# A fourth output unit held ahead of an expert loop, arrays laid over one another for it, unread products in the opening, and tokens picked with the selection as weights

**Profiler page.** One profiled execution on the slowest core, in us unless ns is written; L12 is line 12 of the kernel. 1 busy time (PEld: TensorE's weight loads), 2 busy tenths in 40 slices (PEclk: granted clock), 3 DMA queues, 4 the chain that ended last, 5 costly groups with the idle time before them and its releaser, 6 DMA issues.

```text
span 2265.7 us, 27252 instructions
## 1 busy us (share of the span) xinstructions
PE 2075.1 (92%) x9046; PEld 1166.8 (52%) x9047; DVE 992.3 (44%) x2276; ACT 554.7 (24%) x1028; POOL 511.8 (23%) x565
## 2 busy tenths in 40 slices
PE   8999899988777778787999999999999999999998
PEld 6867788733333333333878844444444444444443
DVE  4955556756666766754573322211121212211112
ACT  3626401312111212122234222221221211211122
POOL 0000000677777777775000000000000000000000
PEclk9999999999989898899999999999999999999999
DMA  8352296899999999998632676999999999999996
GB/s 316 112 222 99 101 381 258 327 410 410 410 410 410 409 409 410 410 409 343 269 142 95 250 320 254 421 428 429 428 428 429 428 429 428 428 429 428 428 428 273
DMA packets 111704, 784.35 MB, mean 346 GB/s; under 512 B 13056, under 2 KB 13312, under 8 KB 80160
## 3 DMA queue, kind: packets, MB, share of 16 engines
q1 hardware_dynamic: 37920, 515.18, 55.0%
q0 software_dynamic: 73728, 268.47, 29.9%
HBM read 782.55 MB, written 1.05 MB: 346 GB/s over the span
## 4 chain that ended last, share of the span: by engine, by line
PE 71%; POOL 9%; DMA 7%; issue 6%; DVE 4%; ACT 2%; POOLq 0%; DVEq 0%; ACTq 0%; SPq 0%
PE ps L811 59%; PE ps L970 9%; DMA ring<-in_peer_v,arena 7%; POOL ring L762 3%; POOL ring L764 3%; PE ps L1242 1%; POOL arena L764 1%; POOL arena L762 1%; DVE ring L1980 1%; ACT arena L1309 1%; PE ps L943 1%; DVE arena L1929 0%; ACT arena L1403 0%; PE ps L1272 0%; ACT L1419 0%
## 5 line engine op out<-in xcount | busy, mean ns | idle before, releaser
L811 PE MATMUL ps<-ring,arena 128*64 128x512 f32 (+2 forms) x3336 | 745.8, 588 | 28.6 <-issue 27.3
L811 PEld LDWEIGHTS ps<-ring,arena 128*64 128x64 f32 (+1 forms) x3336 | 259.4, 140 | 488.0 <-issue 486.2
L811 PE MATMUL ps<-arena,ring 128*128 128x256 f32 (+1 forms) x2272 | 489.9, 375 | 3.8 <-DVE arena L1723 3.2
L970 PE MATMUL ps<-ring,arena 128*128 128x512 f32 x768 | 385.1, 658 | 115.5 <-ACT arena L1309 115.5
L811 PEld LDWEIGHTS ps<-arena,ring 128*128 128x128 f32 x2272 | 420.4, 190 | 66.4 <-issue 7.1
L970 PEld LDWEIGHTS ps<-ring,arena 128*128 128x128 f32 x768 | 158.2, 211 | 337.8 <-issue 190.4
L1980 DVE CUSTOM_DVE_ANT_0 ring<-ring,ps 128x1024 f32<-128x1024 f32 x192 | 232.6, 1220 | 155.8 <-DMA ring<-in_peer_v,arena 155.1
L1638 ACT COPY arena<-ps 128x512 f32<-128x512 f32 (+1 forms) x165 | 89.1, 540 | 722.3 <-PE ps L811 666.1
L2294 DVE TENSOR_TENSOR arena<-ps,arena 128x512 f32<-128x512 f32 x66 | 45.7, 692 | 419.7 <-PE ps L1242 419.7
L811 PE MATMUL ps<-arena 128*128 128x128 f32 (+4 forms) x1502 | 214.4, 297 | 9.7 <-ACT arena L1293 6.1
L970 PE MATMUL ps<-arena 128*128 128x512 f32 (+2 forms) x608 | 201.4, 577 | 17.4 <-ACT arena L1309 15.7
(11 more groups left out here) (338 smaller groups left out, 1274.2 us busy)
## 6 DMA issues: line engine op xcount, KB each, us to landing
ring<-in_w_exp SPq DMA_DIRECT2D x189, 2048.0 KB, 15.9
ring<-in_w_in SPq DMA_DIRECT2D x24, 2048.0 KB, 8.6
ring<-in_w_ada SPq DMA_DIRECT2D x12, 2048.0 KB, 8.9
ring<-in_w_out SPq DMA_DIRECT2D x4, 2048.0 KB, 8.2
ring<-in_w_peer_q SPq DMA_DIRECT2D x4, 2048.0 KB, 10.7
arena<-in_w_exp SPq DMA_DIRECT2D x3, 2048.0 KB, 13.3
ring<-in_w_br_rnn SPq DMA_DIRECT2D x4, 1280.0 KB, 7.4
ring<-in_w_br_attn SPq DMA_DIRECT2D x2, 2048.0 KB, 14.0
```

What stands on the lines that cost most here:

```text
L811: return pe.matmul(o, l, r, start=start, stop=stop)
L970: return pe.matmul(o, l, r, start=start, stop=False, skip_group_check=True)
```

**Timings so far.**

| what | value |
|---|---|
| median of 3 runs | 2266.09 us (2263.09 to 2266.9) |
| the profiled execution, its own time | 2267.5 us |
| its span, first to last instruction | 2265.7 us |
| TensorE (PE) busy | 2075.1 us |
| VectorE (DVE) busy | 992.3 us |
| ScalarE (ACT) busy | 554.7 us |
| GpSimd (POOL) busy | 511.8 us |
| mean granted clock of TensorE | 0.972 |

**Computes.**

```
logits = h @ w_router + b_router                  # 256 x 32
top, idx = top_k(logits, 4); gates = softmax(top) # four experts a token
for each expert e, for the tokens that chose it:
    z = h @ w_exp_in[e] + b_exp_in[e]             # 1024 x 2048
    g, u = min(z[gate half], 7), clip(z[other half], -7, 7)
    a = g * sigmoid(1.702 * g) * (u + 1)
    y += gate * (a @ w_exp_out[e] + b_exp_out[e]) # 1024 x 1024
x = x + g2 * y ; out = rms_norm(x) * final_g
```

**Modification.** A fourth expert's unit 5 is held ahead; `RESERVED` becomes (8, 13, 18, 23). For its 2 MB the arrays of the expert stage are laid over one another (`g2_row` over `z_sb`, `before` over `u_act`, `slots4_i` over `sg_act`, `final_row` over `b2`), the token buffers shrink, and the arena grows by 1232 words. The row for `final_g` is loaded only after the last bias products.

The tokens of the next pass are gathered as rows: `sel` (128 x 64) is the weight, rows of h stream, 512 at a time, into the upper and lower 64 partitions of one bank. ScalarE copies that bank, and four transposes turn it. The jobs are now Zg, Zu, Tg, Tu, G, combine, X, S, D.

In the opening TensorE multiplies `ones` by `ident` 8 times before `ss1` and 12 times after it, into a bank that nobody reads.

```diff
-EXPERT_JOBS = (("Zg", 4), ("Zu", 5), ("Tg", 6), ("G0", 7), ("Tu", 4), ("G1", 5), ("S", 6), ("D", 7))
+EXPERT_JOBS = (("Zg", 4), ("Zu", 5), ("Tg", 6), ("Tu", 4), ("G", 7), ("X", 5), ("S", 6), ("D", 7))
-RESERVED = (9, 14, 19)
+RESERVED = (8, 13, 18, 23)
...
-        xg = carve("M", KD, P)
+        xg_rows = carve("M", 512)
...
+        xg = carve("M", 4, 2, NS)
+        sel = carve("M", TT, NS)
...
-        reserve = [carve("M", SLOT), carve("M", SLOT), x_and_h]
+        reserve = [carve("M", SLOT) for _ in range(3)] + [arena[:, x_at:x_at + SLOT]]
...
-            for j, job in enumerate((("wo", 3), ("g2r", 1), ("h3r", 3))):
+            for j, job in enumerate((("wo", 3), ("wo", 3), ("g2r", 1), ("h3r", 3))):
                 B.filled(sp, *job)
                 sp.dma_start(reserve[j], a["w_exp"][RESERVED[j], 5]).then_inc(s_reserve[j], 16)
             sp.wait_ge(s_slots, 1)
+            sp.wait_ge(s_bsum, 1)
             sp.dma_start(final_row, a["final_g"].partition_broadcast(P)).then_inc(s_row, 16)
...
+            def busy(n):
+                for _ in range(n):
+                    mm(ps[:, N_BANKS - 1, 0:P], ones, ident, True, True)
+
+            busy(8)
...
+                    if kind == "ss1":
+                        busy(12)
...
-            def gather(b, half):
+            def gather_rows(b):
+
+                for t in range(TT):
+                    for half in range(2):
+                        last = mm(ps[half * NS:(half + 1) * NS, b, :], sel[:, t, :],
+                                  h3_rows[:, t, half * 512:(half + 1) * 512], t == 0, t == TT - 1)
+                return last
+
+            def turn_rows(b):
 
                 for j in range(4):
-                    c = 4 * half + j
-                    for t in range(TT):
-                        last = mm(ps[:, b, j * P:(j + 1) * P], h3_rows[:, t, c * P:(c + 1) * P], sel[:, t, :],
-                                  t == 0, t == TT - 1)
+                    last = pe.transpose(ps[:, b, j * P:(j + 1) * P], xg_rows[:, j * P:(j + 1) * P], ident)
                 return last
...
                 turn(q, 0, "Tg")
+                turn(q, 1, "Tu")
                 pe.wait_ge(s_sel, q + 2)
-                X.claim(pe, q, "G0")
-                filled_by(gather(EXPERT_BANK["G0"], 0), "G0")
-                turn(q, 1, "Tu")
-                X.claim(pe, q, "G1")
-                filled_by(gather(EXPERT_BANK["G1"], 1), "G1")
+                X.claim(pe, q, "G")
+                filled_by(gather_rows(EXPERT_BANK["G"]), "G")
                 combine(q)
+                pe.wait_ge(s_xr_rows, q + 2)
+                X.claim(pe, q, "X")
+                filled_by(turn_rows(EXPERT_BANK["X"]), "X")
...
-                tokens(0, "G0")
-                tokens(1, "G1")
+                copy_out("G", xg_rows, ps[:, EXPERT_BANK["G"], :], s_xr_rows)
+                copy_out("X", xg.rearrange("p j h s -> p (j h s)"), ps[:, EXPERT_BANK["X"], :], s_xg)
...
-                numbers = slots4[:, bass.ds(part * P, P)]
+                numbers = slots4[:, bass.ds(part * P, P if gated else NS)]
```

More of the change, by code:

```diff
@@ L341, in build_program @@
         ring = ctx.enter_context(nc.sbuf_tensor("ring", [P, 6 * SLOT], F32))
-        arena_words = 27400
+        arena_words = 28632
         arena = ctx.enter_context(nc.sbuf_tensor("arena", [P, arena_words], F32))
@@ L479, in build_program @@
         b2 = carve("K", D)
+        final_row = b2
         at["M"] = at["fixed"]
         h3_rows = carve("M", TT, D)
-        xg = carve("M", KD, P)
+        xg_rows = carve("M", 512)
+        hm = carve("M", 4, P)
         z_sb = carve("M", 2, 512)
+        g2_row = z_sb.rearrange("p a b -> p (a b)")
         g2_halves = carve("M", 512)
-        final_row = carve("M", D)
-        sel = carve("M", TT, P)
+        xg = carve("M", 4, 2, NS)
+        sel = carve("M", TT, NS)
         selg = carve("M", TT, P)
-        hm = carve("M", 4, P)
+        slot_of, gate_rows, picked = (carve("M", TT, E) for _ in range(3))
+        n_pass = carve("M", 4, E)
+        hit = carve("M", 2, E)
+        of_pass = carve("M", 2, P)
+        assert at["M"] == at["fixed"] + 6 * D
         yg = carve("M", 512)
         g_act, u_act, sg_act = carve("M", 4, P), carve("M", 4, P), carve("M", 4, P)
+        before = u_act[:, 0, :]
+        slots4_i = sg_act.rearrange("p a b -> p (a b)")
         bias_now = carve("M", 2 * KD)
         selgT = carve("M", T)
-        g2_row = carve("M", D)
-        slot_of = carve("M", TT, E)
-        before = carve("M", P)
         slots4 = carve("M", 4 * P)
-        slots4_i = carve("M", 4 * P)
-        n_pass = carve("M", 4, E)
         table = carve("M", 2, E)
         pass_i, pass_no = carve("M", 2), carve("M", 2)
-        hit = carve("M", 2, E)
         logits = carve("M", E + 4)
@@ L516, in build_program @@
         g2_diag = carve("B", KD, P)
-        assert at["B"] <= kept and at["M"] + 2 * SLOT <= kept, (at["B"], at["M"], kept)
-        x_and_h = arena[:, x_at:x_at + SLOT]
-        reserve = [carve("M", SLOT), carve("M", SLOT), x_and_h]
+        assert at["B"] <= kept and at["M"] + 3 * SLOT <= kept, (at["B"], at["M"], kept)
+        reserve = [carve("M", SLOT) for _ in range(3)] + [arena[:, x_at:x_at + SLOT]]
         y_rows = ring[:, 0:TT * D].rearrange("p (a b) -> p a b", b=D)
@@ L636, in build_program @@
         s_selgT = sem("gated_selection_transposed")
+        s_bsum = sem("output_biases_summed")
+        s_xr_rows = sem("expert_token_rows_copied")
         s_xg = sem("expert_tokens_ready")
@@ L1056, in _ @@
                     for half in range(2):
-                        add(ps[:, 2 * i + half, :], gT[:, i * P:(i + 1) * P], b2[:, half * 512:(half + 1) * 512])
+                        last = add(ps[:, 2 * i + half, :], gT[:, i * P:(i + 1) * P],
+                                   b2[:, half * 512:(half + 1) * 512])
+                    if i == TT - 1:
+                        last.then_inc(s_bsum, 1)
                 if job not in B.place:
@@ L1191, in _ @@
                 elif kind == "xg":
+                    B.claim(pe, *job)
                     if i == 0:
@@ L1194, in _ @@
                         pe.wait_ge(s_h3r, 4)
-                    B.claim(pe, *job)
-                    gather(b, i).then_inc(full[b], 1)
+                        gather_rows(b).then_inc(full[b], 1)
+                    else:
+                        pe.wait_ge(s_xr_rows, 1)
+                        turn_rows(b).then_inc(full[b], 1)
                 elif kind == "h3r":
@@ L1232, in hidden @@
                     for half in range(2):
-                        last = mm(ps[half * NS:(half + 1) * NS, EXPERT_BANK[job], :], xg[:, c, 0:NS],
+                        last = mm(ps[half * NS:(half + 1) * NS, EXPERT_BANK[job], :], xg[:, c % 4, c // 4, :],
                                   w1_unit[2 * n + half][:, c, :], c == 0, c == KD - 1)
@@ L1258, in _ @@
                 e = pe.value_load(expert_of[0:1, bass.ds(q, 1)].bitcast(I32), min_val=0, max_val=E - 1)
-                pe.wait_ge(s_xg, q * 2 + 2)
+                pe.wait_ge(s_xg, q + 1)
                 hidden(q, e, 0, "Zg")
@@ L1612, in _ @@
                     B.filled(act, *job)
-                    own(act.copy(xg[:, 4 * i:4 * i + 4, :], bank.rearrange("p (a b) -> p a b", b=P)))
+                    own(act.copy(xg_rows if i == 0 else xg.rearrange("p j h s -> p (j h s)"), bank))
                     act.sem_inc(free[b], 1)
-                    act.sem_inc(s_xg, 1)
+                    act.sem_inc(s_xr_rows if i == 0 else s_xg, 1)
                 elif kind == "h3r":
```

8 lines of the change are left out of this document (1 added, 7 removed).

**After the run.** New time over old: 0.9949, so faster.

The changed kernel takes 2255.05 us (median of 5 runs, 2253.69 to 2257.66) beside 2266.9 us for the kernel before on the same chip; the ratio is 0.9949, 95% interval 0.9938 to 0.9960. On another chip it was 0.9958 (0.9944 to 0.9972). The forecast was 2253.2, range 2249.5 to 2258.0. So the direction and the range held. The gain was 9.5 to 11.9 us where the sum said 12.9; two of its terms had the wrong sign and one was too large, which the profiles and the experiments show one by one.

What follows compares the result with a forecast made beforehand. The prediction took the weight stream (DMA), not TensorE, to bound the expert loop. Terms 4.9 + 2.7 + 0.9 + 0.4 + 4.0 = 12.9 us brought the median from 2266.09 to 2253.2 us, range 2249.5 to 2258.

Steps and rivals of the forecast that it cites:

- The fourth unit: Weight stream in the expert loop: one 2 MB load fewer after 1402.91, 170 units instead of 171, -4.9 us.
- The pass: Expert loop: row gather shortens a pass by 0.9 us; three passes before the stream resumes at 1402.91 give -2.7 us.
- The tail: After the loop's last stall one shortened middle of a pass remains, -0.9 us; earlier stalls before Zu grow 1.5 to 2.4.
- Before the loop: Row gather and turn ahead of the loop: PE turns the table of passes at 1309.05 instead of 1309.52, -0.4 us.
- The opening: Unread products hasten the sum of squares and keep the first product at full clock, -4.0 us (bounds 0 and 4.6).
- That PE is the bound: Rival, expert loop: all 33 passes give 0.9 us each, time 2232; chance 0.02.
- that the pass becomes longer than the stream's: Rival, expert loop: half-width pairs do not overlap, turn back waits; pass 29.25 us, time 2284; chance 0.03.
- That the changes of form eat the gain: Rival, expert loop: changes of form and the copy leave the pass no shorter, 3.6 less, 2256.8; chance 0.07.
- The first rival: Opening: clock still drops in the first product or VectorE takes back the gain; 0 to 1.5, time 2256.5; chance 0.2.
- Its clock half: Opening: the clock still drops in the first product, as an idle 1.0 us remains ahead; rival's shared chance 0.2.

Runs made afterwards that it cites:

- the three held units: Changed kernel with three units held ahead (experts 9, 14, 19) instead of four: 2262.22 us, 0.9977 of the kernel before (0.9967 to 0.9987).
- the execution of 2260.11 us: Second further profiled execution of the changed kernel without the unread products of the opening: 2260.11 us, copy of the first product at 25.56.

**Why the prediction was right, and by how much it was off.**

**The fourth unit, forecast -4.9.** Right. 4.5 us in the profiles' stretch, 4 to 6 by the ratios. Between the profiles of the kernel before and of the changed kernel it shows as 4.11: the changed kernel has two thin windows behind slow products, 0.8 us each, the kernel before one at the start of its stream, 1.0 us. Its load and its copy cost nothing: four copies of 3.60 us on POOL and no wait at D for them.

**The pass, forecast -0.9.** 27.63 became 26.80, -0.83. The wait for the copy (0.87 from turn to turn where four transposes need 0.49) and the changes of form were sized about right. Three passes gave -2.50 where -2.7 stood.

**The tail, forecast -0.9: the step that failed.** The prediction said that the gain turns into a longer stall before Zu, 1.5 to 2.4 us; it did, to 2.36. It said that this costs nothing but the gain. It does cost: stalls of this length let the clock fall in 8 of 11 cases, and where that is the last pass the end moves by +1.7. With the -0.83 of the pass the tail came out at +0.81. That is this execution: over all nine profiles that have such stalls the last Zu is slow in five, and in the other four, where the pass before it was the slow one, the end comes 30.4 to 30.5 us after its start, which is the forecast -0.9. The experiments that fill the stall, with unread products or with parts of the gather, show that the idle time is the cause, and the one with the row gather alone shows that the faster pass brings it about. In the middle of the loop the slow product is hidden by the stream (the stall of the next pass shrinks from 2.36 to 0.66), save the two thin places, 0.8 us each.

**Before the loop, forecast -0.4.** The sign was wrong: +0.44 from the gather to the loop. The row gather takes 1.94 us to the modelled end of its last record where 1.72 stood (in the loop the next record starts 1.87 us after the gather's first, 0.07 before that end), PE waits 0.89 for the copy (0.58) and its two hand-overs, about as forecast, and then stand 0.52 us of issue ahead of the table's turn, where the forecast had none. What PE does in them no run shows.

**The opening, forecast -4.0.** In the profiles the lead at the copy is 3.70 us: 0.85 from the earlier root, where 1.55 stood. The forecast had four records of the sum left behind the last square; in the profile the last square is done at 9.02 and ten of the sixteen records start after it, the earliest ones having run at half pace. The other part is 2.9 us from the first product, where 3.0 stood. That the lead is 4.54 by the gather before the loop is luck: in the second profile of the changed kernel the copy is 0.2 us earlier and the loop starts 0.9 later. The mechanism was right and its size was off: the unread products keep the clock up in all seven profiles that have both of them (copy of the first product at 20.4 to 21.8), but without them it holds too in three of five. The single trace of the kernel before showed the fall, 0.50 in the first product, and the prediction took it for every run. That records run ahead of the sum of squares bring it to full pace, on which the term rests, was the author's estimate; no run shows it as a rule. In the eight profiles with the eight products ahead of the sum, six records a microsecond are reached by the window from 9; in four of the six without them that window is the one from 9, 10, 11 and 11. Alone on the kernel before the products are worth 2.3 us (0.2 to 4.3). In three executions of the changed kernel without the products the full pace came in the windows from 9, 10 and 11 us, and the copy stood at 21.39, 22.36 and 25.56. The prediction gave this spread no weight in its term.

**The rivals.** That PE is the bound, and that the pass becomes longer than the stream's, are both excluded, by the three held units and by 26.8 us. That the changes of form eat the gain is excluded too. The row gather with its changes of form took 1.87 us where 1.73 stood, 0.14 more; the runs do not show what the time is spent on. The first rival was that the clock still drops or VectorE takes back the gain, and that the opening gives 0 to 1.5 us. Its clock half did not come: in all seven profiles with the unread products the copy stands 7.2 us after the start of the first product. Its price is not excluded, since the products alone are worth 2.3 us (0.2 to 4.3).

**The total.** That the median came within 1.9 us of the forecast is partly luck: between the two profiled executions 3.0 us are missing from the sum, and 0.5 more would be without the opening's 4.54.

What stays open: the groups of times in the kernel without unread products, which neither the first product's clock nor that of the last Zu (1.7 us) explains alone; and what changes the lead between the opening and the loop. At the 97.31 us piece of the chain that starts at 268.82 in the kernel before and at 265.97 in the changed one it is 2.85 us, 0.9 less than at the copy (in the execution without unread products at 2259.26 us 1.9 less), and at the gather before the loop it is 4.54.

**What to carry to other kernels.**

Where a loop is bound by its stream of weights, as here, a faster engine does not gain in the loop but idles longer (1.51 us became 2.36 before Zu), and on TensorE that idle time took the clock with it in 72 of 100 stalls of 2.3 us or more (0.50, 8.78 us for 7.09): put useful work that does not need the late weights into the stall, up to the point where what is left behind the late product still covers the next engine's copy. In this kernel that was half of a gather; in the profiles it is worth 4.8 us. And a single trace shows one execution's clock: before a term is sized by it, ask whether the fall is there in every run.

**What the runs showed of the hardware.**

- An idle time of 1.5 us before Zu never took the clock (0 of 16 stalls in the kernel before, 0 of 17 in the kernel before with unread products), nor did one of 1.6 to 2.0 us (0 of 6, in four profiles). One of 2.3 to 2.4 us did in 8 of 11, 8 of 12 and 8 of 12 cases (the changed kernel twice, the row gather alone), and in 72 of 100 over all nine profiles that have such stalls. It never did in two passes running: the pass after a slow one stalls only 0.6 to 0.9 us, since the slow product has used up the slack (2.36 - 1.69 = 0.67).
- The same idle time of 3.18 us in the opening stands in six profiles. The granted clock was 0.50 in most of the first product in two, in part of it in one, and held in three.
- In the opening the granted clock reads 1.00 before its first fall even where the records come at half pace (in the execution of 2260.11 us 1.00 in the windows from 10 and from 11, with four records in the one and six in the other); there the pace of the records has to be read beside it.
- Twelve records of extra work in each pass, 1.3 us at 0.11 us a record, cost 1.7 us a pass ahead of the resumption of the stream (92.72 us from the loop's start for 87.68, in three passes).
